# The prompt's x issued in four blocks, ahead of a wait for the small loads, in a two-layer trunk kernel

## The diff under test

The wait for the small loads moves behind the load of x, and that load is cut into four of 128 tokens each; TensorE's wait counts five loads in place of two. Nothing else differs.

```diff
             load_small(sp, SMALL[1::2])
+            for j in range(NPT):
+                sp.dma_start(xtok[:, j, :], x_prompt[0][j * P:(j + 1) * P, :]).then_inc(in_loaded, 16)
             sp.wait_ge(small_loaded, 16 * N_SMALL)
-            sp.dma_start(xtok, x_prompt[0].rearrange("(j p) d -> p j d", p=P)).then_inc(in_loaded, 16)
             load_mod(range(SPB))
...
-            pe.wait_ge(in_loaded, 16 * 2)
+            pe.wait_ge(in_loaded, 16 * (NPT + 1))
             n = turn_rows(x_groups(), n)
```

## The computation

```python
cs = jax.nn.silu(c)
for i in range(DEPTH):                       # 2
    mod = cs @ w_mod[i] + b_mod[i]           # w_mod[i] is 1024 x 6144
    sh1, sc1, g1, sh2, sc2, g2 = jnp.split(mod, 6, axis=-1)
    h = modulate(x, norm_g[i, 0], sh1, sc1)  # rmsnorm(x, g) * (1 + sc1) + sh1
    mix = pool_mixer(h, ...) if i % 2 == 0 else recurrent_block(h, ...)
    x = x + g1[:, None, :] * mix
    h2 = modulate(x, norm_g[i, 1], sh2, sc2)
    x = x + g2[:, None, :] * moe(h2, router_w, router_b, w_gate[i], w_up[i], w_down[i])  # 16 experts, top 2
```

## Baseline

| | before |
|---|---|
| median of 3 runs (lowest to highest) | 1003.84 us (1003.04 to 1005.55) |
| profiled execution: its own time / its span | 1005.01 us / 1003.3 us |
| TensorE matmul busy | 870.8 us, 87% of the span |
| VectorE busy | 327.6 us, 33% |
| ScalarE busy | 181.3 us, 18% |
| moved by DMA | 310.90 MB, 310 GB/s mean |
| chain that ended last | PE 24%, DVE 4%, DMA 4%, ACT 1% |

### Its profile

One profiled execution on the slowest core, in us unless ns is written; L12 is line 12 of the kernel. 1 busy time (PEld: TensorE's weight loads), 2 busy tenths in 40 slices (PEclk: granted clock), 3 DMA queues, 4 the chain that ended last, 5 costly groups with the idle time before them and its releaser, 6 DMA issues. The chain is left out here.

```text
span 1003.3 us, 16024 instructions
## 1 busy us (share of the span) xinstructions
PE 870.8 (87%) x6734; PEld 429.2 (43%) x6734; DVE 327.6 (33%) x714; ACT 181.3 (18%) x337; POOL 61.8 (6%) x142
## 2 busy tenths in 40 slices
PE   3778869999999997289999999986899999999850
PEld 3324423333333332158888788855333333333210
DVE  6665751121111211263430138248211211121117
ACT  2302500000000000041121670455100000000003
POOL 1000010011100000000000000000100000001000
PEclk9779779999999999689999999988899999999985
DMA  8999899999999999889022001224799999999986
GB/s 314 396 423 421 351 421 419 419 420 358 369 421 393 411 422 422 326 311 334 1 84 84 1 6 79 85 91 184 302 420 420 352 329 405 420 390 417 421 310 243
DMA packets 58697, 310.90 MB, mean 310 GB/s; under 512 B 8157, under 2 KB 11533, under 8 KB 27897
## 3 DMA queue, kind: packets, MB, share of 16 engines
q1 hardware_dynamic: 48496, 279.57, 69.5%
q0 software_dynamic: 6336, 17.83, 4.8%
q10 hardware_dynamic: 3793, 12.46, 3.5%
HBM read 294.16 MB, written 21.28 MB: 314 GB/s over the span
## 5 line engine op out<-in xcount | busy, mean ns | idle before, releaser
L757 PE MATMUL banks<-ring,work 128*32 128x512 f32 x1872 | 271.2, 598 | 7.1 <-DMA ring<-in_moe_w_up_dram 5.4
L757 PE MATMUL banks<-work 128*32 128x512 f32 x624 | 141.5, 593 | 0.0
L757 PEld LDWEIGHTS banks<-ring,work 128*32 128x32 f32 x1872 | 72.4, 110 | 135.1 <-issue 129.6
L779 PE MATMUL banks<-ring,work 128*32 128x512 f32 x1008 | 129.1, 596 | 0.0
L970 PE MATMUL banks<-hT,ring 128*128 128x272 f32 x512 | 118.6, 393 | 1.1 <-issue 0.8
L970 PEld LDWEIGHTS banks<-hT,ring 128*128 128x128 f32 x512 | 96.9, 190 | 22.8 <-issue 2.0
L1748 DVE SCALAR_TENSOR_TENSOR work<-banks,work 128x512 f32<-128x512 f32 x44 | 33.0, 751 | 189.1 <-PE banks L779 188.3
L757 PE MATMUL banks<-hT,work 128*32 128x512 f32 x320 | 71.9, 594 | 0.0
L779 PEld LDWEIGHTS banks<-ring,work 128*32 128x32 f32 x1008 | 36.5, 110 | 71.8 <-issue 71.8
L1735 DVE TENSOR_TENSOR work<-work,banks 128x512 f32<-128x512 f32 x22 | 15.1, 688 | 147.2 <-PE banks L757 147.2
L779 PE MATMUL banks<-work 128*32 128x512 f32 x240 | 58.6, 600 | 3.7 <-DMA work<-in_moe_w_down_dram 2.5
(11 more groups left out here) (286 smaller groups left out, 871.9 us busy)
## 6 DMA issues: line engine op xcount, KB each, us to landing
ring<-in_w_mod_dram SPq DMA_DIRECT2D x48, 1024.0 KB, 19.5
ring<-in_moe_w_up_dram SPq DMA_DIRECT2D x48, 1024.0 KB, 11.8
ring<-in_moe_w_gate_dram SPq DMA_DIRECT2D x42, 1024.0 KB, 10.6
ring<-in_moe_w_down_dram SPq DMA_DIRECT2D x42, 1024.0 KB, 14.3
work<-in_moe_w_gate_dram SPq DMA_DIRECT2D x14, 1024.0 KB, 11.1
work<-in_moe_w_down_dram SPq DMA_DIRECT2D x14, 1024.0 KB, 12.9
work<-in_moe_w_up_dram SPq DMA_DIRECT2D x12, 1024.0 KB, 12.7
hT<-in_moe_w_gate_dram SPq DMA_DIRECT2D x8, 1024.0 KB, 11.6
```

The source lines that it names most:

```text
L757: last = pe.matmul(bank[part][c0:c0 + cn, :], xe[b][:, k, c0:c0 + cn], w[:, kk, :], start=(k == 0), stop=(k == DC - 1))
L779: last = pe.matmul(bank[2 + half][c0:c0 + cn, :], hidT[b][:, k, c0:c0 + cn], w[:, kk, half * HALF:(half + 1) * HALF], start=(k == 0), stop ...
```

## Timing with the edit

About level: a run takes 0.29% more time than it did.

The changed kernel takes 1007.46 us, the median of 20 runs (1003.26 to 1009.60); the kernel before takes 1004.80 us over as many (999.78 to 1006.45). The ratio is 1.0029, with a 95% interval of 1.0018 to 1.0040. By that interval the change costs 1.8 to 4.0 us; the prediction had a gain of 1.7.

The account below looks back on a forecast made before the run. The prediction took the start to be bound by x's arrival and mod(1)'s end by the weight-piece stream, with the gain carried through; 1003.84 - 1.7 gave 1002.1 us, range 999.8 to 1004.5 us.

Parts of the forecast that it names:

- TensorE waits for x at the start: Start of the kernel: TensorE idles 7.71 us for x's 2 MB and begins to turn x at 14.57 us.
- pieces near the end of `mod(1)`: Near the end of mod(1), TensorE's waits for weight pieces are 1.53, 1.40 and 0.55 us.
- both gate what follows: Path through x: gain about 1 us; piece stream sets mod(1)'s end and the pool mixer's gate, gain carried to the end.
- The step that failed: SyncE's queue at the start: removing the small-load wait takes out 1.9 us for x and every weight piece behind it.
- The price of sharing the DMA engines with the state loads: Start, DMA engines: the sum has no term for it; only x sharing with the last small loads is named, as a risk.
- The three added issues: SyncE's queue, from cutting x: three more issues of about 0.42 us each, said to fit into the time won.
- 1.5 to 1.9: Stream of weight pieces: the end of mod(1) should come 1.5 to 1.9 us earlier.
- The case named as the strongest for the other side: Start: x delays last small loads, constants about 1 us late, TensorE's clock falls elsewhere; time about 1004.8 us.

## Review

### Why the prediction was wrong

The main cause of the slowdown: x, issued 1.9 us earlier, is in flight together with ScalarE's loads of the samples' states (120, 24 and 8 rows of 4 KB), and then the packets of both are slow, until later than before. With both in flight (8 to 10 us) a 4 KB packet takes 0.28 us, where x alone takes 0.164; the slow stretch ends at 13 us, where it ended at 9; and at the same DMA share of about 1 the engines move 285 GB/s between 5 and 16 us in place of 347. x lands 2.1 us later, the last piece of `mod(1)` comes 1.93 us later, and the kernel takes 1007.46 us in place of 1004.80. With the state loads left out of both kernels the same change brings x 1.29 us sooner and that piece 1.69 us sooner, and the medians are 1001.60 us with x early and 1002.40 with x behind the wait (a difference within their intervals).

- That TensorE waits for x at the start, and for pieces near the end of `mod(1)`, was right. That both gate what follows is likely, as the medians moved the way of the last piece, but no trace shows it. The experts of the first layer began 1.54 us later in the changed kernel's execution; but with x cut in four behind the wait, where the last piece came as before (59.85 us against 59.81), they began 1.23 us sooner than before.
- The step that failed: that the wait of 1.9 us taken from SyncE's queue would come back as 1.9 us "for x and for every weight piece queued behind it". The wait cost the DMA engines nothing. From 5 us on they were busy (share 1.02 in 5 to 6 us) with the state loads of the other queue, which had them nearly to itself until 7 us (58 of the 59 packets in 6 to 7 us) and for three quarters of the time until 8 us. The issue time of a queue was taken for the start time of the transfers, and no row of the prediction tells what the DMA engines did in 5 to 8 us. Only without the state loads does the gap appear: DMA share 0.86 between 5 and 16 us with x behind the wait, 0.98 with x early.
- The price of sharing the DMA engines with the state loads, which decided the outcome, stood in the sum at nothing, and no reason was given.
- The three added issues were mis-sized. The four issues of x took 2.44 us of SyncE's queue, 0.61 each where 0.42 was forecast, so the pieces were issued from 6.19 us on, against 6.09 before. Even by the forecast's own numbers only 1.9 - 3 x 0.42 = 0.6 us was left for them, not 1.5 to 1.9. This is not what cost the time: without the state loads the pieces were issued from 6.00 us on with x early and from 6.05 with x late, and still the last one came 1.69 us sooner.
- The cut in four is not the main cause. With the cut alone, behind the wait, x was turned at 14.48 us and the ratio to before was 1.0004 (0.9991 to 1.0018). With the early issue alone, as one load, x was turned at 16.11 us, against 16.67 with both; these 0.56 us, of one execution each, are all that the traces leave to the cut.
- The case named as the strongest for the other side, that x's packets delay the last small loads and with them VectorE's constants, had the right resource and the wrong victim: the constants were not late (the last began at 14.76 us against 14.73). It was x, and all behind it.
- The range of 999.8 to 1004.5 us was too narrow at the top even so: the kernel before alone spreads from 999.78 to 1006.45 us over 20 runs, and its median over them is 1.0 us above the 1003.84 us of three runs from which the sum started.

Why those packets are slow is shown in part. The state loads are slow even with the engines nearly to themselves (0.28 us a packet in 6 to 7 us of the kernel before). With the pool state's 120 rows replaced by 128 rows of x, of the same size and at the same place, two queues run together at 0.18 us a packet, and x is turned 2.12 us sooner than in the changed kernel; while the 24 and 8 rows of the other two states follow, packets are slow there too (0.27 us). So it is not the second queue as such, but something of those loads: their layout over 120, 24 and 8 partitions most likely, though the replacement also read another tensor. The Trainium skill, page "DMA: Bandwidth & Descriptors", section "Why a DMA increments its semaphore by 16 and not by 1", says that a transfer is spread over the largest number of engines up to 16 that divides its rows; by that rule 120 rows go to 15 engines. The same page of the Trainium skill, section "The descriptor swizzle", says that in a transfer of 128 partitions each engine writes one port of SBUF. Engines that cross each other's ports would fit what was measured, but the rows here do not tell which engine served a packet, so this stays argued. What is also open: how much of the 2.7 us between the medians belongs to the lag of 1.2 us that the two profiled executions show at the end, and how much to other executions; the interval of 1.8 to 4.0 us holds a lag of 1.93 us, not one of 1.2.

Moving the state loads behind x does not mend it: x was then turned at 12.87 us, but the same slowing fell on the pieces of `w_mod` (349 GB/s in 16 to 30 us in place of 420), whose last came 2.64 us later than before, and the ratio was 1.0009 (0.9996 to 1.0021).

### What to carry to other kernels

Before an issue is moved forward, look at what the DMA engines do in the time that is to be won, over all queues: here a wait of 1.9 us in one queue cost the transfers nothing, as another queue's loads filled the engines. A wait that looks idle may also keep two transfers apart. Where a load of other than 128 rows (120, 24 and 8 here) runs beside a bulk stream, read the time of the packets (16 engines x stretch x share / packets, tiny packets left out of the count) alone and mixed.

### What the runs showed of the hardware

- Two queues in flight together are not slow as such (0.18 us a 4 KB packet with 128 rows on the second one), but the state loads of 120, 24 and 8 rows are slow themselves (0.28 us a packet) and slow the stream beside them: 0.28 us a packet of either queue with x beside them, and with them among the pieces of `w_mod` in 16 to 30 us DMA moved 349 GB/s in place of 420.
- x's first packets were slow with nothing beside them. With x behind the wait and no state loads, x's 44 packets of 7 to 8 us took 0.29 us each, and its 97 of 8 to 9 us took 0.16.
- The DMA share does not tell whether packets are fast: it was 1.02 and 1.00 between 5 and 16 us where 347 and 285 GB/s were moved.
- A lag of this size can be lost in a single execution, and TensorE's granted clock differs between executions. With the early issue alone, the profiled execution had its last piece of `mod(1)` 1.24 us later than the one of before, but multiplied it in 1.06 us in place of 1.94: the granted clock was 1.00 in 50 to 64 us (the upper level, 2.4 GHz, all the time) against 0.73 (both levels). TensorE had been busy for as long in 30 to 50 us in both (15.36 and 15.35 us, at 0.76 and 0.77). Its experts began at 145.78 us against 148.95, with a mean granted clock of 0.89 against 0.82 over 50 to 145 us. The clock is not the whole of such differences: with the cut alone it was 0.82 there too, and the experts began at 147.72 us.
